# Residual quarters in a new order ahead of a dense gate projection, with the row of inverse roots spread one weight chunk later

## The edit

The last two chunks of the output projection are no longer done one after the other: for each quarter of h, the products of both chunks are done together (finish_part), in the order (tile 0, half 0), (tile 1, half 0), (tile 0, half 1), (tile 1, half 1), which all counters of the seam then follow (BY_HALF). Three of the four groups of transposes are put between and within the quarters, the fourth within the first gate chunk. That gate chunk is done in two halves of the contraction (gate_features): channels 0 to 511 for both column halves, the last transposes after the first of these, then channels 512 to 1023. The square sums of both tiles move behind the rounding of the four quarters and of weight chunk C_FF + 1, and spread_row(1) from behind the first gate chunk to behind the second chunk of the pair, the first up chunk. The number of matmuls and transposes is the same.

```diff
@@ -418,6 +418,7 @@
         TURN_ATT = 3 + HEADS + 4 + TT + 4 + 4 * KVH
 
         GROUPS = ((0, 0), (0, 1), (1, 0), (1, 1))
+        BY_HALF = ((0, 0), (1, 0), (0, 1), (1, 1))
         FRESH_1 = [banks[4], banks[5], banks[2], banks[3]]
         FRESH_2 = {(0, 0): banks[6], (0, 1): banks[7], (1, 0): banks[4], (1, 1): banks[5]}
         LO_FFN, LO_KV, LO_Q = 4, 8, 12
@@ -637,18 +638,18 @@
                 act.wait_ge(ssq_ready, count)
                 nc.scalar.activation(rstd[:, at:at + n], ssq[:, at:at + n], ACT.Sqrt, bias=eps[:, :], scale=1.0 / width).then_inc(root_ready, 1)
 
-            def norm_stats(i, tiles=range(TT)):
+            def norm_stats(i, tiles=range(TT), order=GROUPS):
 
                 for t in tiles:
                     if i:
-                        act.wait_ge(h_part, 4 * (i - 1) + 2 * t + 2)
+                        act.wait_ge(h_part, 4 * (i - 1) + order.index((t, 1)) + 1)
                     spare = hidT[1][:, 0:2, :, :].rearrange("p g m t -> p (g m t)") if i == 3 else xs[:, t, :]
                     nc.scalar.activation(spare, h[:, t, :], ACT.Square, accum_out=tok_sum[:, i, t:t + 1]).then_inc(stats_ready, 1)
 
-            def fresh_round(hi, gain_at, turned_at, group):
+            def fresh_round(hi, gain_at, turned_at, group, order=GROUPS):
 
                 t, half = group
-                act.wait_ge(fresh_turned, turned_at + 2 * t + half + 1)
+                act.wait_ge(fresh_turned, turned_at + order.index(group) + 1)
                 for k in range(4):
                     kt = 4 * half + k
                     ins = nc.scalar.activation(hi[:, kt, P * t:P * t + P], FRESH_2[group][:, P * k:P * k + P], ACT.Copy,
@@ -762,11 +763,12 @@
             turn_split(ht_hi, 2)
             turn_split(ht_hi, 3)
             round_to(C_FF)
-            norm_stats(1, [0])
-            for group in GROUPS:
-                fresh_round(ht_hi, 16, 4, group)
-            norm_stats(1, [1])
+            fresh_round(ht_hi, 16, 4, (0, 0), BY_HALF)
+            fresh_round(ht_hi, 16, 4, (1, 0), BY_HALF)
+            fresh_round(ht_hi, 16, 4, (0, 1), BY_HALF)
+            fresh_round(ht_hi, 16, 4, (1, 1), BY_HALF)
             round_to(C_FF + 1)
+            norm_stats(1, [0, 1], BY_HALF)
             for b in range(FF // 256):
                 g = C_FF + 2 * b
                 round_to(g + LEAD)
@@ -921,10 +923,10 @@
                     rest_chunk(c, c % RAW, c % SPLIT)
                     nxt[0] += 1
 
-            def fresh_rest(hi, lo, gain_at, lo_at, group):
+            def fresh_rest(hi, lo, gain_at, lo_at, group, order=GROUPS):
 
                 t, half = group
-                dve.wait_ge(fresh_hi, lo_at + 2 * t + half + 1)
+                dve.wait_ge(fresh_hi, lo_at + order.index(group) + 1)
                 for k in range(4):
                     kt = 4 * half + k
                     ins = nc.vector.scalar_tensor_tensor(
@@ -955,13 +957,13 @@
                 nc.vector.tensor_copy(dst, src).then_inc(turn_free, 1)
                 td[0] += 1
 
-            def add_part(c, done, group, bank, scale):
+            def add_part(c, done, group, bank, scale, order=GROUPS):
 
                 t, half = group
                 if group == (1, 1):
                     dve.wait_ge(chunk_used, c + 1)
                 else:
-                    dve.wait_ge(part_done, done + 2 * t + half + 1)
+                    dve.wait_ge(part_done, done + order.index(group) + 1)
                 part = h[:, t, 512 * half:512 * half + 512]
                 if scale is None:
                     nc.vector.tensor_tensor(part, part, bank[:, :], ADD).then_inc(h_part, 1)
@@ -1145,15 +1147,15 @@
             turn_rest(ht_hi, ht_lo, 2)
             turn_rest(ht_hi, ht_lo, 3)
             rest_to(C_FF)
-            add = lambda t, half: add_part(C_FF - 1, 0, (t, half), HGRN_OUT[t][half], None)
-            rest = lambda t, half: fresh_rest(ht_hi, ht_lo, 16, LO_FFN, (t, half))
+            add = lambda t, half: add_part(C_FF - 1, 0, (t, half), HGRN_OUT[t][half], None, BY_HALF)
+            rest = lambda t, half: fresh_rest(ht_hi, ht_lo, 16, LO_FFN, (t, half), BY_HALF)
             add(0, 0)
-            add(0, 1)
             add(1, 0)
             rest(0, 0)
+            add(0, 1)
+            rest(1, 0)
             add(1, 1)
             rest(0, 1)
-            rest(1, 0)
             rest(1, 1)
             rest_to(C_FF + 1)
             for b in range(FF // 256):
@@ -1462,9 +1464,9 @@
                                                       rows(t)[:, P * kt:P * kt + P], ident)
                     ins.then_inc(turned, 1)
 
-            def turn_fresh(t, half, at):
-
-                pe.wait_ge(h_part, at + 2 * t + half + 1)
+            def turn_fresh(t, half, at, order=GROUPS):
+
+                pe.wait_ge(h_part, at + order.index((t, half)) + 1)
                 bank = FRESH_2[(t, half)]
                 for k in range(4):
                     kt = 4 * half + k
@@ -1527,6 +1529,25 @@
                     turn_fresh(1, 0, then_turn)
                     turn_fresh(1, 1, then_turn)
 
+            def finish_part(c, k0, n_k, hi, lo, bank, t, q, since=None, between=None):
+
+                tok, cut = slice(P * t, P * t + P), slice(512 * q, 512 * q + 512)
+                for i in range(2):
+                    if t == q == 0:
+                        pe.wait_ge(split_ready, c + i + 1)
+                    wh, wl = split_view(w_hi, c + i, D), split_view(w_lo, c + i, D)
+                    for k in range(2):
+                        kt = k0 + 2 * i + k
+                        if t == q == 0:
+                            split_since(since, kt)
+                        ins = product(bank[:, :], (hi[:, kt, tok], lo[:, kt, tok]), (wh[:, k, cut], wl[:, k, cut]), False, kt == n_k - 1)
+                    if (t, q) == (1, 1):
+                        ins.then_inc(chunk_used, 1)
+                    if i == 0 and between is not None:
+                        turn_fresh(*between)
+                if (t, q) != (1, 1):
+                    ins.then_inc(part_done, 1)
+
 
             pe.wait_ge(blank_ready, 1)
             for _ in range(10):
@@ -1644,8 +1665,11 @@
 
             def project_hgrn(i):
 
-                to_rows(C_OUT + i, D, 2, 2 * i, KT, ht_hi, ht_lo, lambda t, q: HGRN_OUT[t][q][:, :], since, "parts",
-                        then_turn=0 if i == N_OUT - 1 else None)
+                to_rows(C_OUT + i, D, 2, 2 * i, KT, ht_hi, ht_lo, lambda t, q: HGRN_OUT[t][q][:, :], since)
+
+            def finish_hgrn(t, q, between=None):
+
+                finish_part(C_OUT + 2, 4, KT, ht_hi, ht_lo, HGRN_OUT[t][q], t, q, since, between)
 
             pe.wait_ge(proj_free, 8)
             readout(6)
@@ -1655,8 +1679,30 @@
             project_hgrn(0)
             turn_pair(2)
             turn_pair(3)
-            for i in range(1, N_OUT):
-                project_hgrn(i)
+            project_hgrn(1)
+            finish_hgrn(0, 0)
+            finish_hgrn(1, 0)
+            turn_fresh(0, 0, 0, BY_HALF)
+            finish_hgrn(0, 1)
+            turn_fresh(1, 0, 0, BY_HALF)
+            finish_hgrn(1, 1, (0, 1, 0, BY_HALF))
+
+            def gate_features(bank):
+
+                pe.wait_ge(split_ready, C_FF + 1)
+                wh, wl = split_view(w_hi, C_FF, 256), split_view(w_lo, C_FF, 256)
+                for part in range(2):
+                    for half in range(2):
+                        cut, dst = slice(P * half, P * half + P), bank[:, 256 * half:256 * half + 256]
+                        if half == 0:
+                            pe.wait_ge(fresh_lo, LO_FFN + 2 * part + 2)
+                        for k in range(4 * part, 4 * part + 4):
+                            nc.tensor.matmul(dst, wh[:, k, cut], ht_hi[:, k, :], start=k == half == 0, stop=False, skip_group_check=True)
+                            nc.tensor.matmul(dst, wh[:, k, cut], ht_lo[:, k, :], start=False, stop=False, skip_group_check=True)
+                            ins = nc.tensor.matmul(dst, wl[:, k, cut], ht_hi[:, k, :], start=False, stop=k == KT - 1, skip_group_check=True)
+                        if part == half == 0:
+                            turn_fresh(1, 1, 0, BY_HALF)
+                ins.then_inc(chunk_used, 1)
 
             def small_product():
 
@@ -1668,9 +1714,11 @@
                 if b >= 2:
                     pe.wait_ge(hid_ready, b - 1)
                 for i in range(2):
-                    to_features(C_FF + 2 * b + i, banks[2 * (b % 2) + i], ht_hi, ht_lo,
-                                {0: LO_FFN + 3, 4: LO_FFN + 4} if b + i == 0 else None)
                     if b + i == 0:
+                        gate_features(banks[0])
+                    else:
+                        to_features(C_FF + 2 * b + i, banks[2 * (b % 2) + i], ht_hi, ht_lo)
+                    if b == 0 and i == 1:
                         spread_row(1)
             small_product()
             down_bank = [[banks[4], banks[5]], [banks[2], banks[3]]]
```

## The program it belongs to

```python
hn = rmsnorm(h, attn_norm[0])
h = h + hgrn2_mixer(hn, ...)            # ends in  o.astype(hn.dtype) @ w_out      (1024 x 1024)
hn = rmsnorm(h, ffn_norm[0])            # h * rsqrt(mean(h*h) + 1e-6) * gain
h = h + swiglu(hn, ffn_w_gate[0], ffn_w_up[0], ffn_w_down[0])
# swiglu: (silu(hn @ w_gate) * (hn @ w_up)) @ w_down,  inner width 2816
# then shared K/V, layer 1: sliding-window attention, then top-2-of-8 routed SwiGLU experts
```

## The kernel as it stood

| | us |
|---|---|
| median of 3 runs | 1324.71 |
| lowest, highest | 1323.34, 1324.81 |
| the profiled execution: its time | 1323.26 |
| the profiled execution: its span | 1321.3 |
| PE busy in the span | 1299.1 (98%) |
| DVE busy | 360.1 (27%) |
| ACT busy | 246.4 (19%) |
| POOL busy | 56.0 (4%) |
| chain that ended last: PE, DVE, ACT | 93%, 3%, 2% |

### One profiled run, no edit

How to read it: one execution, slowest core, us unless ns; L and a number is a source line. 1 busy time by engine, 2 the same in 40 slices (tenths; PEclk the granted TensorE clock), 3 DMA queues, 4 the chain that set the end, 5 groups by cost and what they waited for, 6 DMA issues and landing times.

```text
span 1321.3 us, 32549 instructions
## 1 busy us (share of the span) xinstructions
PE 1299.1 (98%) x14662; PEld 879.8 (67%) x14662; DVE 360.1 (27%) x539; ACT 246.4 (19%) x370; POOL 56.0 (4%) x50
## 2 busy tenths in 40 slices
PE   8999999999899999999999999999999999999998
PEld 8998899988767533555745655665574575566565
DVE  5875555554875401000000100100100010010011
ACT  5554544443743100000000000000000000000000
POOL 1001000000000320000000000000000000001600
PEclk9999999999999899999999999999999999999999
DMA  9866555565522899999999999999999999999992
GB/s 321 269 210 225 185 182 177 187 223 191 184 96 72 360 421 420 415 419 418 416 419 419 418 418 418 418 410 419 419 404 420 418 407 418 416 409 414 419 413 110
DMA packets 114199, 442.52 MB, mean 335 GB/s; under 512 B 9284, under 2 KB 55700, under 8 KB 83348
## 3 DMA queue, kind: packets, MB, share of 16 engines
q1 hardware_dynamic: 107904, 424.75, 81.5%
q10 hardware_dynamic: 4820, 11.53, 2.5%
q0 software_dynamic: 1344, 4.20, 0.8%
HBM read 434.12 MB, written 12.08 MB: 338 GB/s over the span
## 4 chain that ended last, share of the span: by engine, by line
PE 93%; DVE 3%; ACT 2%; issue 1%; DMA 0%; ACTq 0%; DVEq 0%
PE bank L1888 44%; PE bank L1900 22%; PE bank L1442 8%; PE bank L1444 8%; PE bank L1443 8%; PE bank L1689 1%; PE bank L1600 1%; DVE w_lo L916 1%; ACT w_hi L626 0%; PE bank L1865 0%; DMA const<-in_shape_constants 0%; ACT ht_hi L654 0%; PE bank L1744 0%; PE bank L1940 0%; DVE q_from L1100 0%
## 5 line engine op out<-in xcount | busy, mean ns | idle before, releaser
L1888 PE MATMUL bank<-more_ring,xT 128*32 128x512 f32 (+1 forms) x3456 | 341.0, 545 | 0.0
L1888 PEld LDWEIGHTS bank<-more_ring,xT 128*32 128x32 f32 x3456 | 164.2, 110 | 163.5 <-issue 84.4
L1888 PE MATMUL bank<-raw,xT 128*32 128x384 f32 (+1 forms) x2688 | 259.3, 532 | 0.7 <-DVE xT L1352 0.7
L1888 PEld LDWEIGHTS bank<-raw,xT 128*32 128x32 f32 x2688 | 122.4, 110 | 127.0 <-issue 76.6
L1411 DVE TENSOR_TENSOR e_hid<-e_silu,bank 128x384 f32<-128x384 f32 (+1 forms) x48 | 26.9, 616 | 542.3 <-PE bank L1888 542.3
L1900 PE MATMUL bank<-more_ring,hidT 128*32 128x256 f32 x3072 | 171.4, 379 | 0.0
L916 DVE TENSOR_TENSOR w_lo<-raw,w_hi 128x2048 fp32r<-128x2048 f32 x62 | 141.5, 2289 | 99.1 <-ACT w_hi L626 99.0
L1900 PEld LDWEIGHTS bank<-more_ring,hidT 128*32 128x32 f32 x3072 | 120.8, 110 | 46.4
L1442 PE MATMUL bank<-ht_hi,w_hi 128*128 128x256 f32 x464 | 129.4, 279 | 1.5 <-DVE ht_lo L930 1.5
L1900 PE MATMUL bank<-raw,hidT 128*32 128x256 f32 x2304 | 129.9, 379 | 0.0
L1444 PE MATMUL bank<-ht_hi,w_lo 128*128 128x256 f32 x464 | 128.9, 278 | 0.0
(11 more groups left out here) (284 smaller groups left out, 898.6 us busy)
## 6 DMA issues: line engine op xcount, KB each, us to landing
more_ring<-in_moe_w_up SPq DMA_DIRECT2D x64, 1024.0 KB, 16.2
more_ring<-in_moe_w_down SPq DMA_DIRECT2D x64, 1024.0 KB, 16.9
raw<-in_moe_w_gate SPq DMA_DIRECT2D x64, 768.0 KB, 15.5
more_ring<-in_moe_w_up SPq DMA_DIRECT2D x64, 768.0 KB, 15.8
raw<-in_moe_w_gate SPq DMA_DIRECT2D x48, 1024.0 KB, 16.1
raw<-in_moe_w_down SPq DMA_DIRECT2D x48, 1024.0 KB, 17.5
more_ring<-in_moe_w_gate SPq DMA_DIRECT2D x16, 1024.0 KB
raw<-in_hgrn_w_in SPq DMA_DIRECT2D x15, 1024.0 KB, 11.8
```

Source lines behind the costliest of these rows:

```text
L1888: ins = nc.tensor.matmul(out_banks[j][GTOK * c:GTOK * c + GTOK, 0:w], xT[:, j, kt, :], chunk[:, c], start=kt == 0, stop=kt == KT - 1)
```

## Forecast, written ahead of the run

TensorE was taken to set the end, only just, with VectorE and ScalarE's serial chain using up its lead; 3.2 us later spreading less 0.2 slack gave +3.0 us, 1327.7 us, range 1325.3 to 1330.3.

## Measured

The edit hardly moved the run time (+0.26%).

| | before | changed |
|---|---|---|
| median, us | 1324.19 (19 runs) | 1326.7 (19 runs) |
| lowest to highest, us | 1321.54 to 1327.0 | 1325.2 to 1330.55 |
| ratio | 1 | 1.0026, 95% interval 1.0019 to 1.0033 |
| profiled execution: time, span, us | 1323.26, 1321.3 | 1326.33, 1324.1 |

The changed kernel is 0.26% slower, by 0.19 to 0.33%. That is some 3.4 us by the ratio, 2.5 us by the medians and 2.8 us by the spans.

A forecast was written before the change was run, and what follows sets the result against it.

The forecast's parts named there:

- The delay enters the chain in full: Gate scaling, first pair: root spreading ends at 158.1 instead of 154.88, 3.2 us later, with VectorE's and ScalarE's splits behind it.
- The chain never catches up: Gate/up stage: VectorE and ScalarE take 11.45 us a pair, TensorE 11.0; the chain starts 5.9 us behind the spreading.
- No slack at the end: First down chunk: TensorE's lead is spent, slack 0 to 0.4 us, so the chain's delay reaches TensorE.
- The seam is won and lost again: First gate chunk ends 2.6 us earlier, near 151.7; lost in waits for split weights, some 0.45 us a pair.
- 3.9 us to be won: Seam: idle times of 0.72 and 1.51 us plus a first gate chunk of 7.15 instead of 5.5 us, clock 0.50.
- The sum: Whole kernel: 3.2 us chain delay less 0.2 us slack, +3.0 us; later stages only shift.
- The rival: Gate/up stage: first pair overlaps more, 2.6 us stay won, 1322.1 us; chance 0.12 given for faster by over 0.2%.

The follow-up runs named there:

- the first four experiments: Changed kernel: spreading put back, 1323.79 us; fourth gate/up chunk split ahead, 1324.93. Kernel before: only spreading late, 1329.8; one more VectorE instruction a pair, 1330.92.

## Looking back

### Why the prediction was right

**Main cause.** The changed kernel is slower (1326.7 against 1324.19 us) because the spreading of the inverse roots (the row by which the gate product is scaled) stands one weight chunk later. VectorE and ScalarE split the weights and treat the products in a fixed order, each waiting for the other, and the first scaling of a gate product, which needs the spread row, is a link of that chain. With the spreading put back alone the kernel took 1323.79 us, a ratio to before of 1.0005 (0.9993 to 1.0016), against 1.0026 (1.0019 to 1.0033) for the whole change; with nothing but the spreading moved later the kernel before took 1329.8 us, 1.0052 (1.0033 to 1.0071).

**The delay enters the chain in full: right.** Forecast was that the spreading ends 3.2 us later; it ended 2.9 us later (157.78 against 154.88), and the first product of gate and up started 2.9 us later (163.68 against 160.78).

**The chain never catches up: right.** Forecast from 11.45 us a pair of chunks for the chain against 11.0 for TensorE. After the change the chain took (277.86 - 163.68) / 10 = 11.42 us a pair. One more VectorE instruction of 0.6 us in each pair of the kernel before cost 0.55% (1330.92 us), and 5.7 us at the third down chunk (the first whose split stands behind the last product of gate and up), while VectorE was 57% busy: the busy share hides a chain that is as long as the stage.

**No slack at the end: right.** Forecast was 0 to 0.4 us. Before the change the third down chunk was split at 280.73 and TensorE began it at 280.88; in the changed kernel 283.34 and 283.49; the same 0.14 to 0.15 us stood there in all six kernels whose chain was not freed. That is the handing over, not slack.

**The seam is won and lost again: right in mechanism.** Forecast was one idle time of about 1.0 us, no fall of the clock and the first gate chunk's end 2.6 us earlier, then waits of about 0.45 us a pair. The trace has one wait of 1.02 us, the clock at 1.00 and the first gate chunk's end 2.7 us earlier. The loss is not spread evenly: five of the pairs begin behind a gap of 0.55 us where 0.11 is the usual distance, and three pairs run at a slower distance of the products, 0.43 us each. With the chain freed (ScalarE rounds the next chunk ahead of the silu), and with a pair of tiny matmuls ahead of every pair of chunks in both, the kernel with the new seam took 1324.68 us and the one with the old seam 1327.07: the seam is worth about 2.4 us when the chain lets it through (the intervals of the two just overlap). In the traces the stretch from the split of the first gate chunk to the first down chunk is 2.7 us shorter, and 1.6 us of this are a fall of the clock that only the old seam's trace has. Without the two tiny matmuls the gain did not show, as told under what stays open.

**One step was stated too firmly.** The prediction counted the fall of the clock in the first gate chunk before as part of "3.9 us to be won". With TensorE's program unchanged up to there and the same wait of 1.50 us, the granted clock fell to 0.50 in some executions and stayed at 1.00 in others (the last section). Where TensorE decides, the fall is worth 7.15 - 5.54 = 1.6 us for the chunk. Where the chain decides it still costs something, as it holds up the spreading: with the fall VectorE waited 0.75 us and copied the row at 154.92, without it (the kernel before with the longer chain) it copied the row at 154.28, directly behind its split. So an execution of the kernel before without the fall starts its chain some 0.6 us earlier, and the change then costs some 3.5 us instead of 2.9 (an estimate from these two traces). In how many timed executions the clock fell there is not known.

**The sum.** +3.0 us was forecast; the ratio gives +3.4, the medians +2.5, the spans +2.8, the place of the third down chunk +2.6. That the sum is hit this closely is partly luck, since the fall of the clock shifts it by some 0.6 us. The rival (the chain catches up, 1322.1 us) did not come; a version of the changed kernel that fills VectorE's wait by splitting the fourth gate/up chunk first did bring the third down chunk to 279.68, 1.2 us ahead of before, in its trace, but its timed runs had a median of 1324.93, above before (1.0012, 1.0 to 1.0025), and what they lost is open.

**What stays open.** The changed kernel with the chain freed and nothing else took 1325.97 us, its twin with the old seam 1322.6; of the 132 comparisons of one execution with one, the twin is faster in 128. The trace shows TensorE's identical products 117.8 ns apart in the one and 113.3 ns in the other for the whole stage, 4.2 us in all. The changed order does not bring this about in every case, as with the tiny matmuls ahead of each pair it runs at 113.5 ns. What sets the distance is not known; only the profiled executions show it. In the changed kernel as it is both distances occur, and the chain covers them: from wait to wait a pair of chunks at 117.8 ns took 11.58 us (226.49 to 238.07) and the next one at 113.3 ns 11.22 us (to 249.29), together 22.80 us, two rounds of the chain.

### What to carry to other kernels

When two engines work off each other in program order, add up one round of their chain and compare it with the round of the engine that seems to set the pace; a busy share of 57%, as here, did not show that the chain decides. Before a small piece of work is moved out of the way of the busiest engine, ask which chain waits for it, and how far ahead that chain is at the end of the stage, not at its start. If it is not ahead, free it first (here by one swap in ScalarE's order), and only then improve the start.

### What the runs showed of the hardware

**Two distances between identical products.** In rows of 128x256 products without waits, with the granted clock at 1.00, the starts lie either 113.3 or 117.8 ns apart, constant over up to 959 products; the distance changes only at the first product of a chunk, behind a wait or another instruction, once with only 0.14 us between the two starts. The Trainium skill (TensorE: Matmul & The Clock Gate, Back-to-back issue gap) gives N / 2.4 + 2.5 ns for the isolated gap of products of N columns at full clock, and says that in a stream of weight loads and products both set the spacing. For 256 columns the formula makes 109.2 ns, an estimate from the page; both measured distances are above it, and here every product has a weight load of its own (14662 of each). Directly behind the spreading alone the row ran at 117.8 ns in the four kernels with the old seam and the spreading at its old place, and at 113.7 ns in the changed kernel with the spreading put back, where TensorE had waited 0.79 us. Behind the two tiny matmuls (32x16) it ran at 113.5 ns in all 20 rows of the two kernels that have them ahead of every pair. Behind both together it ran at 117.5 to 117.8 ns in two kernels and at 113.3 to 113.7 ns in three. With the longer chain the two distances take turns: from 214.7 us on the first chunk of each of the last five pairs ran at 117.8 ns and the second at 113.7. That regularity speaks against a chance draw at each break.

**The same idle time, another clock.** With the old seam the granted clock of 148 to 150 us was 0.50 in three traces (the kernel before, with only the spreading late, with tiny matmuls ahead of each pair) and 1.00 in two (with the longer chain, with the chain freed), at the same wait of 1.50 or 1.51 us. The kernel with only the late spreading, and then the one with the longer chain:

```profile
148.00:150.00 2.00, 2.00 (x11) 2.00 (x11) 0.63 (x1) 2.00 (x2) 0.61 (x1) 0.50 0.00 0
```

```profile
148.00:150.00 2.00, 2.00 (x20) 2.00 (x20) 0.32 (x2) 2.00 (x3) 0.90 (x2) 1.00 0.00 0
```

11 against 20 products in the same 2 us. The first gate chunk took 7.15 us with the fall (147.13 to 154.28) and 5.54 us without (146.97 to 152.51). In the kernel with the longer chain, without the fall, VectorE copied the spread row without waiting:

```profile
154.28 0.42 DVE L938 COPY rstd_row<-bank 128x256 f32<-128x256 f32 x1
```

**Falls of the clock in other places.** The same happens far from the change, and it goes with differences between executions of one kernel. With the chain freed, the old seam's trace has the clock at 0.50 from 402 to 404 us, the new seam's has not:

```profile
402.00:404.00 2.00, 2.00 (x18) 1.67 (x14) 1.64 (x2) 0.01 (x1) 0.00 (x0) 0.50 0.00 0
```

```profile
402.00:404.00 2.00, 1.22 (x9) 0.80 (x9) 1.64 (x3) 2.00 (x11) 0.00 (x0) 1.00 0.00 0
```

From the first down chunk to the end these two took 1321.9 - 268.00 = 1053.9 and 1322.8 - 271.04 = 1051.8 us. Of 23 executions of the kernel before that were timed with the first four experiments, the six with a mean granted clock of 0.999 took 1320.64 to 1323.86 us and the five with 0.994 took 1325.06 to 1327.32. A single profiled execution can therefore be 2 us off its kernel's median in either direction, and a difference of this size is read within a stage or from many executions.
